# A hybrid decoder layer on eight cores: gate weights cached in bf16, contiguous merged pieces, new norm transpose banks, earlier table loads

**Profiler page.** How to read it: one execution, slowest core, us unless ns; L and a number is a source line. 1 busy time by engine, 2 the same in 40 slices (tenths; PEclk the granted TensorE clock), 3 DMA queues, 4 the chain that set the end, 5 groups by cost and what they waited for, 6 DMA issues and landing times.

```text
span 3833.8 us, 49832 instructions; the slowest of 8 cores (3816.7 to 3833.8 us)
## 1 busy us (share of the span) xinstructions
PE 3644.3 (95%) x18824; PEld 1726.7 (45%) x18824; DVE 1406.7 (37%) x2109; ACT 1032.8 (27%) x1657; POOL 242.7 (6%) x401
## 2 busy tenths in 40 slices
PE   6979899989999999979899999999998999999999
PEld 3434344444554445534444444444443444444444
DVE  3362244434333523312444444300124555554001
ACT  2421144314552456502222222100022222221000
POOL 0011000110001000000000000000000000000000
PEclk9989999999999999989999999999999999999999
DMA  9939975698549964497444444565883444354564
GB/s 181 142 54 175 169 130 91 124 185 141 96 70 177 163 117 86 79 203 169 82 73 79 76 76 79 121 139 119 177 191 83 83 69 85 67 87 88 110 124 107
DMA packets 88314, 447.45 MB, mean 117 GB/s; under 512 B 9104, under 2 KB 17552, under 8 KB 44560
## 3 DMA queue, kind: packets, MB, share of 16 engines
q0 software_dynamic: 47232, 339.76, 52.9%
q1 hardware_dynamic: 40704, 104.28, 8.8%
q10 hardware_dynamic: 144, 0.22, 0.0%
HBM read 742.03 MB, written 41.94 MB: 204 GB/s over the span
## 4 chain that ended last, share of the span: by engine, by line
PE 88%; DVE 4%; DMA 4%; issue 2%; ACT 1%; another core or an unknown queue 1%; POOL 0%; DVEq 0%; SPq 0%; ACTq 0%; POOLq 0%
PE ps L341 83%; PE ps L833 5%; DMA sb_big<-x 2%; DMA sb_scr<-sinT 1%; ACT sb_scr L344 1%; DVE sb_scr L347 1%; DVE sb_big L347 1%; DMA sb_wr<-w_c 1%; PE ps L396 1%; DVE sb_scr L356 0%; DVE sb_big L356 0%; DVE ps L356 0%; DVE sb_rr L703 0%; PE ps L664 0%
## 5 line engine op out<-in xcount | busy, mean ns | idle before, releaser
L341 PE MATMUL ps<-sb_big,sb_wr 128*128 128x512 bf16 x9216 | 2054.5, 381 | 5.3 <-ACT sb_big L344 2.5
L341 PEld LDWEIGHTS ps<-sb_big,sb_wr 128*128 128x128 bf16 x9216 | 896.4, 98 | 1050.5 <-issue 23.2
L341 PE MATMUL ps<-sb_wr,sb_big 128*128 128x512 bf16 x4864 | 1072.1, 383 | 40.1 <-DMA sb_big<-m_s 20.4
L341 PEld LDWEIGHTS ps<-sb_wr,sb_big 128*128 128x128 bf16 x4864 | 478.4, 99 | 618.9 <-issue 61.1
L356 DVE SCALAR_TENSOR_TENSOR sb_scr<-ps,sb_pp,sb_scr 128x1023 f32<-128x1023 f32 x352 | 451.2, 1282 | 564.0 <-ACT sb_scr L344 544.9
L344 ACT ACTIVATE sb_scr<-ps,sb_pp 128x1024 f32<-128x1024 f32 x176 | 212.0, 1204 | 933.3 <-PE ps L341 933.3
L344 ACT ACTIVATE sb_scr<-ps 128x512 bf16<-128x512 f32 (+3 forms) x768 | 375.0, 545 | 299.0 <-PE ps L341 288.3
L347 DVE TENSOR_TENSOR sb_scr<-ps,sb_scr 128x512 f32<-128x512 f32 x64 | 44.2, 692 | 553.6 <-PE ps L341 551.9
L833 PE MATMUL ps<-sb_big,sb_wr 128*128 128x512 bf16 x1024 | 230.5, 386 | 14.2 <-DMA sb_wr<-w_c 11.7
L344 ACT ACTIVATE sb_scr<-sb_big 128x512 bf16<-128x512 f32 (+2 forms) x101 | 69.9, 692 | 544.5 <-DVE sb_big L356 515.7
L341 PE MATMUL ps<-sb_scr,sb_big 128*128 128x512 bf16 (+3 forms) x640 | 184.6, 352 | 17.6 <-ACT sb_scr L344 11.1
(11 more groups left out here) (87 smaller groups left out, 1186.1 us busy)
## 6 DMA issues: line engine op xcount, KB each, us to landing
sb_wr<-w_c POOLq DMA_DIRECT2D x112, 1024.0 KB, 10.4
sb_wr<-w_up POOLq DMA_DIRECT2D x88, 1024.0 KB, 10.1
sb_wr<-w_t POOLq DMA_DIRECT2D x48, 1024.0 KB, 13.1
sb_wr<-w_dn POOLq DMA_DIRECT2D x40, 1024.0 KB, 11.6
sb_wr<-w_b POOLq DMA_DIRECT2D x32, 1024.0 KB, 10.4
sb_big<-x SPq DMA_DIRECT2D x32, 512.0 KB, 20.9
h_s<-sb_big SPq DMA_DIRECT2D x32, 512.0 KB, 12.0
sb_scr<-h_s SPq DMA_DIRECT2D x64, 256.0 KB, 12.9
```

Of the source, the lines that this page charges most:

```text
L341: S.add("pe", lambda e: e.matmul(out, lhsT=lhsT, rhs=rhs, start=start, stop=stop, **kw), reads=reads, writes=[PS(bank)])
```

**Old kernel.**

| What | Value |
|---|---|
| Time before, 3 runs | median 3850.5 us (3842.28 to 4335.85) |
| The profiled execution | 3835.38 us; its span 3833.8 us on the slowest core (3816.7 on the fastest) |
| PE busy | 3644.3 us, 95% of the span |
| DVE, ACT, POOL busy | 1406.7, 1032.8, 242.7 us |
| Chain that ended last | PE 88%, DVE 4%, DMA 4%, issue 2%, ACT 1% |
| Pieces of DMA in that chain | x 29.5 us (from 3 us), w_c 12.9 (398), sinT 49.7 (431), x 30.4 (792), w_c 13.8 (1220) |
| PE waits for DVE before a transpose (L396) | 55.7 us in 22 waits over the span, longest 6.7 |
| PE not busy from 380 to 500 us (end of merge 0, start of proj 1) | 17.2 us |
| PE not busy from 1680 to 1720 us (end of merge 3, start of wo 0) | 20.4 us, one wait for `sb_big<-m_s` |
| sinT and cosT loads, issue to landing | median 41.1 and 34.9 us for 256 KB |
| m_s stores, issue to landing | median 28.7 us for 512 KB |

**Task.**

```python
a = rms_norm(h, norm1_g)
q, k, v, u, sv, gates = jnp.split(a @ w_in, split_points, axis=-1)
q = apply_rope(rms_norm(q.reshape(..., 8, 2, 64), q_norm_g), cos, sin)   # k likewise
o = diff_attention(q, k, v, lam)              # causal, 8 heads, two softmaxes each
o = rms_norm(o, subln_g) * (1.0 - lam_init)
att_branch = o.reshape(bsz, seq, 1024) @ w_att_out
sgu = spatial_gating(gelu(u), gelu(sv), ...)  # layer norm, causal 128x128 mix per chunk
sgu_branch = sgu @ w_sgu_out
g_att, g_sgu = jnp.split(jax.nn.sigmoid(gates + b_gate), 2, axis=-1)
h = h + (g_att * att_branch + g_sgu * sgu_branch) @ w_out
c = rms_norm(h, norm2_g)
up = causal_dwconv(c @ w_up, conv_w, conv_b)
gate_ff, val_ff = jnp.split(up, 2, axis=-1)
h = h + (gelu(gate_ff) * val_ff) @ w_down
```

**Modification.** There are five edits.

- A DRAM tensor `c_s` gets bf16 copies of the eight `ga` slabs. They are written by eight DMAs from DRAM to DRAM with a cast, each issued by GpSimd just ahead of what follows the issue of one `gs` slab in tile 0 (`extra`). The `ga` loads of all four tiles then read the 1 MB copy (`wcached`) instead of the 2 MB float32 slab.
- The merged pieces lie 512 elements apart instead of 1024, so that the store to `m_s` reads 4 KB per partition in one piece instead of four pieces of 1 KB.
- In `wo`, the two halves of a chunk's transposes go to two PSUM banks instead of one, and `T2n(c - 2)` is recorded ahead of `rows(c)`.
- The rope tables of the next tile are loaded ahead of `merge` instead of after it; those of tile 0 are issued in `first_hook`. There, only one weight slab may be issued until the second chunk's hook has recorded all four norms.
- In tile 0, head 0, the causal mask is multiplied on GpSimd instead of VectorE.

```diff
--- before.py
+++ after.py
@@ -165,6 +165,7 @@
     sin_d = din("sinT", [128, SEQ])
     out_d = nc.dram_tensor("out", [SEQ, D], F32, kind="ExternalOutput").ap()
     h_d = nc.dram_tensor("h_s", [SEQ, D], F32, kind="Internal").ap()
+    c16_d = nc.dram_tensor("c_s", [8, 128, 4096], BF16, kind="Internal").ap()
     m_d = nc.dram_tensor("m_s", [NTILE, 128, 16, 512], BF16, kind="Internal").ap()
 
     S = Sched()
@@ -230,8 +231,8 @@
             return big[:, o:o + 1024].bitcast(F32), KB(o, 1024)
 
         def mg(j, t0, n):
-            o = O_TS + j * 1024
-            return big[:, o + t0:o + t0 + n], KB(o, 1024)
+            o = O_TS + j * 512 + t0
+            return big[:, o:o + n], KB(o, n)
 
         def vn(c, c0, n):
             o = O_TS + 12 * 1024 + c * 1024 + c0
@@ -279,8 +280,15 @@
 
         plan = []
 
+        dep = {}
+        extra = {}
+
         def wplan(tag, ap, kd, ncol):
             plan.append((tag, ap, kd, ncol))
+
+        def wcached(tag, k, kd, ncol):
+            dep[len(plan)] = [("c16", k)]
+            wplan(tag, c16_d[k], kd, ncol)
 
         for ti in range(NTILE):
             for b in range(4):
@@ -292,12 +300,14 @@
             for b in range(4):
                 wplan(f"sv{b}", wt_d[2 + b // 2, b % 2], 8, 512)
             for b in range(8):
+                if ti == 0:
+                    extra[len(plan)] = [(b, wc_d[12 + b, 0])]
                 wplan(f"gs{b}", wc_d[20 + b, 0], 16, 256)
             for b in range(4):
                 wplan(f"sgu{b}", wb_d[4 + b, 0], 8, 512)
             for g in range(4):
-                wplan(f"ga{2 * g}", wc_d[12 + 2 * g, 0], 16, 256)
-                wplan(f"ga{2 * g + 1}", wc_d[13 + 2 * g, 0], 16, 256)
+                wcached(f"ga{2 * g}", 2 * g, 16, 256)
+                wcached(f"ga{2 * g + 1}", 2 * g + 1, 16, 256)
                 wplan(f"att{g}", wb_d[g, 0], 8, 512)
         for t2 in range(2):
             for b in range(8):
@@ -311,17 +321,19 @@
                 wplan(f"dn{cb}_5", we_d[cb, 0], 4, 512)
 
         hold = {}
-        wst = dict(issued=0, next=0, released=[False] * len(plan))
-
-        def wpump(limit=None):
-            while wst["issued"] < (len(plan) if limit is None else limit):
+        wst = dict(limit=1, issued=0, next=0, released=[False] * len(plan))
+
+        def wpump():
+            while wst["issued"] < wst["limit"]:
                 n = wst["issued"]
                 if n >= NS and not wst["released"][n - NS]:
                     break
                 tag, src, kd, ncol = plan[n]
                 slot = n % NS
                 S.add("pool", lambda e, dst=wr[:, slot, 0:kd * ncol], src=src: e.dma_start(out=dst, in_=src),
-                      reads=hold.pop(n, []), writes=[("w", slot)], dma_key=("w", slot))
+                      reads=hold.pop(n, []) + dep.get(n, []), writes=[("w", slot)], dma_key=("w", slot))
+                for k, cs_ in extra.get(n, []):
+                    S.add("pool", lambda e, k=k, cs_=cs_: e.dma_start(out=c16_d[k], in_=cs_), reads=[], writes=[("c16", k)], dma_key=("c16", k))
                 wst["issued"] += 1
 
         def wacq(tag):
@@ -413,6 +425,12 @@
         tff = scr[:, TF_OFF:TF_OFF + 5120].bitcast(F32)
         cst, tk = x0(0)
         dma(pp[:], pp_d, [], ["pp"], "c0", eng="act")
+
+        def cs_load(ti, eng):
+            for i, (src, key) in enumerate(((cos_d, "cos"), (sin_d, "sin"))):
+                t, k = cs(i)
+                dma(t, src[:, ti * T:(ti + 1) * T], [], k, key, eng=eng)
+
         for c in range(4):
             t, k = x0(c)
             dma(t, x_d[c * 128:(c + 1) * 128, :], [], k, ("x0", c))
@@ -421,7 +439,7 @@
         S.add("pool", lambda e: e.memset(big[:, O_V:O_V + 128 * VH].rearrange("p (a b) -> p a b", b=VH)[:, :, 128:VH], 1.0),
               writes=[("v", j) for j in range(16)] + KB(O_V, 128 * VH))
         hold[0] = x0(0)[1]
-        wpump(1)
+        wpump()
         S.add("dve", lambda e: e.memset(col(sc, SC_EPS), EPS), writes=["sc_eps"])
         S.add("dve", lambda e: e.memset(col(sc, SC_NH), -0.5), writes=["sc_nh"])
         S.add("dve", lambda e: e.memset(sc[0:64, SC_M0:SC_M0 + 1], 1.0), writes=["sc_m"])
@@ -455,6 +473,8 @@
                     dma(cst[:, 0:1024], wT_d, x0(3)[1], KB(O_TS, 2048), "c3")
                     dma(cst[:, 1024:1280], lamb_d, [], KB(O_TS + 2048, 512), "c4")
                     dma(b2[:].rearrange("p a b -> p (a b)"), bs_d, [], ["b2"], "c2")
+                    cs_load(0, "sp")
+                    wst["limit"] = len(plan)
                     wpump()
             elif c == 0:
                 T1(3, 1, SL0[3])
@@ -766,7 +786,7 @@
                         act(p_[:, i, c0:512], ps[:, sb_, c0:512], AF.Exp, [PS(sb_)], [pk[i]])
                     if r >= 0:
                         trb = cm[:, TRI, :].unsqueeze(1).broadcast_to([128, 2, 128])
-                        tt(p_[:, :, c0:c0 + 128], p_[:, :, c0:c0 + 128], trb, ALU.mult, pk + ["cm"], pk)
+                        tt(p_[:, :, c0:c0 + 128], p_[:, :, c0:c0 + 128], trb, ALU.mult, pk + ["cm"], pk, eng="pool" if ti == 0 and hd == 0 else "dve")
                     fb["clock"] += 2 * (512 - c0) / 2.4
                     if j == 0 and hd == 0:
                         fill(16 * MM, True)
@@ -855,9 +875,9 @@
                     if g == 3 and ti < NTILE - 1 and q % 2 == 1:
                         T1(q // 2, 0)
                 wrel(n)
-                o = O_TS + 4 * g * 1024
-                dma(m_d[ti, :, 4 * g:4 * g + 4, :], big[:, o:o + 4096].rearrange("p (a b) -> p a b", a=4)[:, :, 0:512],
-                    KB(o, 4096), [("md", ti, g)], ("md", g))
+                o = O_TS + 4 * g * 512
+                dma(m_d[ti, :, 4 * g:4 * g + 4, :].rearrange("p a b -> p (a b)"), big[:, o:o + 2048],
+                    KB(o, 2048), [("md", ti, g)], ("md", g))
 
         def side_norm1(ti):
             tok = 4 * ti
@@ -913,13 +933,10 @@
         O_H = 16384
 
         for ti in range(NTILE):
-            tok0 = ti * T
-            c_, ck = cs(0)
-            s_, sk = cs(1)
-            dma(c_, cos_d[:, tok0:tok0 + T], [], ck, "cos")
-            dma(s_, sin_d[:, tok0:tok0 + T], [], sk, "sin")
             proj(ti)
             last = attention(ti)
+            if ti < NTILE - 1:
+                cs_load(ti + 1, "sp")
             merge(ti, side_norm1(ti + 1) if ti < NTILE - 1 else side_mix(), last)
 
         def hid(k, t0, n):
@@ -957,7 +974,7 @@
                 src, sk = stgs(c % 4)
                 for hf in range(2):
                     dst, dk = fT_dst(O_K, hf, c * 128)
-                    norm_T(src, sk, hf, c, dst, dk, PP_N2G)
+                    norm_T(src, sk, hf, (c if hf == 0 else (c + 1 if c < 7 else 6)), dst, dk, PP_N2G)
 
             def evac(cb, c):
                 t, tk_ = hh(c, cb * 512, 512)
@@ -996,9 +1013,9 @@
                             wrel(n0)
                         group(cb, 1, c, wk1, wv1)
                         evac(cb, c)
-                        rows(c)
                         if c >= 2:
                             T2n(c - 2)
+                        rows(c)
                     wrel(n1)
             return [lambda: T2n(6), lambda: T2n(7)]
 
```

**Forecast.** The prediction took PE, 95% busy, to bound the kernel. Its terms, 36 + 45 + 8 - 4 = 85 us off 3846, gave 3761 us, 8 times in 10 between 3728 and 3812.

**After the run.** The kernel now needs 3.5% less time.

The changed kernel takes 3713.0 and 3714.9 us, against 3842.3, 3850.0 and 3850.5 us for the kernel before: a ratio of 0.9653, 95% interval 0.9624 to 0.9681, faster by 3.5%. (Executions in which a whole die ran at a lower clock are left out, here and in all that follows.) I had predicted 3761 us, and my range ended at 3728: the direction was right, the gain was about 134 us (between the means) in place of 85.

A forecast was written before the change was run, and what follows sets the result against it.

The forecast's parts named there:

- PE sets this time, at 95% busy, so only its idle stretches can be won or lost: Whole kernel: PE, 95% busy, bounds the time, so a change can win or lose only where PE stands idle.
- the transposes: Last column block of both output products: PE's waits for VectorE, 20.8 and 22.7 us, shrink by 36 us.
- the merge ends: Ends of the merges, held by DMA: PE loses an estimated 60 us there, of which 45 us return.
- I estimate 60 us in all, of which 45 return: Ends of the merges: estimate from three windows and those beside them, with earlier sine table and 4 KB stores included.
- the copies: First attention: eight copies at 6.5 us each need 52 us, about fit into idle DMA share, and cost 4 us.
- the start: Start of the kernel: holding back three weight slabs that compete with the first slab gives about 8 us.
- The edges: Output products' transposes: the part of the 20.8 and 22.7 us of waits left standing when 36 us were taken off.
- eight slabs of fewer bytes: Merges: a slab takes 3.7 us of DMA instead of 6.5, so eight give back about 22 us a merge.
- a rival at 3900 us: First attention: copies taking 30 us instead of 6.5 delay gate slabs and hold PE some 140 us; no chance of its own.

**Why the time came out lower than predicted.**

The change won 122.4 us between the two profiled executions. 56.8 us of it came from the norm transposes, by the second PSUM bank, and 65.9 us at the ends of the four merges, where traffic had overfilled the DMA engines and held up x, the tables and GpSimd's weight issues; there the bf16 cache wins all of it with either the contiguous store or the earlier rope tables beside it, and the contiguous store alone, in the kernel before, won 35.5 us between profiled spans.

**The step that failed: "PE sets this time, at 95% busy, so only its idle stretches can be won or lost."** I held PE's busy time fixed and, for the transposes, added up waits alone. PE's busy time fell by 28.3 us for the same 18824 instructions: 13.9 us in the transposes, 12.3 at the merge ends, 2.5 in the first attention. By the trace's record of the granted clock PE worked 80.8 us at 1.2 GHz before and 27.9 us after; half of the difference, 26.5 us, is what the clock gave back. A wait of 3 to 4 us cost more than itself, because some of the matmuls after it ran at a lower clock. The timeline of PE in the kernel before, in its first norm transposes:

```profile
1827.12 3.62 PE L341 MATMUL ps<-sb_wr,sb_big 128*128 128x512 bf16 x16
...
1834.24 0.61 PE L396 MATMUL ps<-sb_cm,sb_big 128*128 128x128 bf16 x8 [3.06 <-DVE sb_big L347]
1834.68 5.30 PE L341 MATMUL ps<-sb_wr,sb_big 128*128 128x512 bf16 x16
```

and two windows of 10 us there (busy and count of PE, PEld, DVE, ACT, POOL; granted clock, DMA share, GB/s):

```profile
1820.00:1830.00 10.00, 6.94 (x41) 3.38 (x40) 3.40 (x5) 2.72 (x3) 0.55 (x1) 0.91 0.13 52
1830.00:1840.00 10.00, 6.94 (x40) 3.26 (x39) 3.40 (x5) 2.72 (x3) 0.55 (x1) 0.83 0.13 52
```

Sixteen matmuls take 3.62 us at full clock; after the second wait they took 5.30 us, and the granted clock of the windows from 1800 to 1840 us was 0.83 to 0.91, so some of the time was spent at 1.2 GHz. With one bank in the changed kernel, waits of 1.5 to 1.6 us stayed before every second half and the clock stayed at 1.00: the transposes of one `wo` (the stretch from the first of them to the matmul after the last) took 45.3 us in place of 32.5, and 11.7 of these 12.8 us were waits.

**A second step failed beside it: "I estimate 60 us in all, of which 45 return".** That estimate for the merge ends counted the matmuls that were missing from windows, so the lower clock was already in it. Letting only three quarters of it return had no row behind it, and all of it returned.

Term by term, the spans give 20.8 us more than forecast for the transposes, 20.9 more for the merge ends, 2.5 more for the copies, 6.3 less for the start and 0.5 less for the rest: 122.4 in place of 85. Some 10 us more come from the base: I subtracted from 3846 us, while the profiled execution of the kernel before took 3835.

**The transposes: forecast 36 us, measured 56.8.** The mechanism was as I put it: half 1 waits for the bank that half 0 filled, and the read of half 0 stands behind row sums. The timeline of VectorE in the kernel before shows the order:

```profile
1815.68 0.16 DVE L949 TENSOR_REDUCE sb_stt<-sb_stt 128x1 f32<-128x4 f32 x1 [0.92 <-ACT sb_scr L344]
1815.94 0.15 DVE L353 TENSOR_SCALAR sb_stt<-sb_stt 128x1 f32<-128x1 f32 x1
1816.05 1.23 DVE L347 TENSOR_TENSOR sb_big<-ps,sb_pp 128x1024 bf16<-128x1024 bf16 x1
1818.13 1.23 DVE L347 TENSOR_TENSOR sb_big<-ps,sb_pp 128x1024 bf16<-128x1024 bf16 x1 [0.86 <-PE ps L396]
```

The transposes of half 0 were issued at 1813.80, and the read of their bank began at 1816.05, behind a sum that had waited for ScalarE; half 1 could start only when that read was over, and then VectorE in turn waited for half 1. In the changed kernel PE writes both halves in one go:

```profile
1750.68 1.06 PE L408 MATMUL ps<-sb_cm,sb_big 128*128 128x128 bf16 x16
1751.58 3.62 PE L353 MATMUL ps<-sb_wr,sb_big 128*128 128x512 bf16 x16
```

The waits that went are about 43 us (20.8 and 22.7 us in the two stretches' windows and one of 1.5 us behind the first, less two of 1.0 us that stayed); of the other 14 us some 12 are clock, and some 2 come from running sixteen transposes in one go (1.06 us) instead of twice eight (0.61 us each). The edges kept 2 us, where I had left 7.5. Of the two edits the bank counts for more: with the old order and two banks the kernel took 3714 us as well, and the two stretches lost only 4.9 of the 56.8 us; with the new order and one bank it took 3736 us, and they lost 25.6. So the order alone takes away a little more than half of the loss, the bank alone nine tenths. The Trainium skill, PSUM — Partial Sum Buffer, section Summary: rules for kernel authors, says to target a different bank where PSUM is read while a matmul runs. The rule names no price; in this case two banks took a stretch from 45.3 to 32.5 us.

**The merge ends: forecast 45 us of an estimated 60, measured 65.9.** The place was right; the discount from 60 to 45 was wrong. The single waits there sum to 53.9 us (2.6, 4.6, 9.8, 9.5, 7.0 and 20.4), and some 12 us are matmuls at the lower clock. The profiled core had lost the most: on five other cores of the same two executions the gain there is 56 to 62 us. The chain of causes was longer than "eight slabs of fewer bytes". The timeline of ScalarE and GpSimd in the kernel before, near the end of merge 0:

```profile
395.13 1.91 ACT L344 ACTIVATE sb_stg<-sb_big 128x2048 bf16<-128x2048 f32 x1 [12.86 <-DMA sb_big<-x]
...
397.54 0.56 POOL L347 TENSOR_TENSOR sb_stt<-sb_stt,sb_sc 128x1 f32<-128x1 f32 x1 [21.83 <-DVE sb_stt L353]
398.10 1.59 POOL L323 DMA_DIRECT2D sb_wr<-w_c  x1
399.68 0.54 POOL L323 DMA_DIRECT2D sb_wr<-w_b  x1
400.21 0.54 POOL L323 DMA_DIRECT2D sb_wr<-w_t  x1
```

The window of the kernel before that holds this (columns as above, in 20 us):

```profile
380.00:400.00 20.00, 17.45 (x78) 7.66 (x77) 1.88 (x3) 3.84 (x5) 2.46 (x3) 0.96 0.69 129
```

The timeline of GpSimd in the changed kernel:

```profile
384.37 0.56 POOL L359 TENSOR_TENSOR sb_stt<-sb_stt,sb_sc 128x1 f32<-128x1 f32 x1 [8.91 <-DVE sb_stt L365]
384.97 1.53 POOL L333 DMA_DIRECT2D sb_wr<-c_s  x1
388.75 0.54 POOL L333 DMA_DIRECT2D sb_wr<-w_b  x1 [2.24 <-PE ps L853]
```

Before, x was issued at 365.9 and landed at 395; the row norm's power on GpSimd, which waits for it, stood 21.8 us idle, and the weight issues stand behind that power in GpSimd's order, so three slabs left together at 398 to 400 us and PE ran out of weights. Meanwhile the DMA engines, full until 380 us (1.03), fell to a share of 0.69. After, the power came at 384.4, with a wait of 8.9 us, and the two slabs behind it left 13 and 11 us earlier, though the merge began at the same time (332.6 and 332.8 us).

What made x, the sine table and `m_s` late was the full DMA engines together with the small pieces of the store, which shares SyncE's queue with them. The two are no sum of parts. With the strided store put back and the cache and early tables kept, nothing was lost (3714 us): the DMA share from 360 to 400 us is 0.70 to 0.79, and the median store lands in 11.5 us. With the store alone made contiguous in the kernel before, at a DMA share still of 1.0 from 340 to 460 us, 35.5 us were won between profiled spans and some 50 in the timed executions, since the store landed in 13.9 us in place of 28.7 and the three large waits vanished. With the cache left out of the changed kernel, 18 us came back. With the tables late again, nothing came back (3710 us). So the cache does all of it, given the early tables; the store does the larger part where the cache is missing; the early tables did nothing that the others had not done. Whether the cache would also do all without the early tables and with the strided store was not run. It stays open: five of the sixteen strided stores still took 27.5 to 33.7 us with the cache, and late tables would stand behind such stores.

The Trainium skill, DMA: Bandwidth & Descriptors, section Queues, rings and completion order, says that each DMA engine takes turns between the queues that it has work for, a packet at a time. By that, fewer and larger pieces on SyncE's queue would get through a backlog of weights sooner; the landing of the same 512 KB in 13.9 us in place of 28.7 agrees with it. The page of the profile counts 40704 packets in the hardware queues before and 34560 with the 4 KB pieces, 6144 fewer: 16 stores of 128 partitions with three pieces less each. No run here shows the turns themselves, so this link is argued, not shown.

**The start: forecast 8 us, measured 1.7.** I expected the first slab earlier, since three others no longer compete. It came at 25.1 us instead of 23.6. It was issued 2.2 us later (9.3 instead of 7.1 us, behind the first quarter of x), and from issue to landing it took 15.7 us where it had taken 16.3, so the other three slabs had hardly held it. That x holds it is likely, not shown. The last quarter of x did land earlier (its square starts at 26.9 instead of 32.7 us), but the second slab is now issued only behind the fourth norm's power at 33.2 us, and the DMA share from 20 to 40 us fell to 0.73. What was won on x was given back on weights. The five kernels that undo one other part, with the same start, reached the first q/k matmul at 64.9 to 67.3 us; the kernel before reached it at 68.5, and at 69.1 with the contiguous store, so the gain is 1 to 4 us.

**The copies: charged 4 us, measured 1.5, within the scatter.** Kernels with the copies ran the first attention in 143.2 to 147.9 us, those without them in 144.2 to 145.9. I had priced a rival at 3900 us: a copy takes 30 us instead of 6.5 and the gate slabs behind it hold PE. Half of it came about. The DMA issues of the changed kernel:

```profile
sb_wr<-c_s POOLq DMA_DIRECT2D x32, 1024.0 KB, 7.5
...
c_s<-w_c POOLq DMA_DIRECT2D x8, 1024.0 KB, 39.8
...
m_s<-sb_big SPq DMA_DIRECT2D x16, 512.0 KB, 10.5
```

A copy landed after 39.8 us, and seven of the eight gate slabs issued among the copies after 21.0 to 44.5 us, where they had taken 10 to 11. But by the times at which their slots came free again, they landed 3 to 24 us before PE needed them. Only a slab of the SGU output product behind them came late, and PE waited for it once, 2.4 us. So the copies did hold the slabs; the four slots of the ring were just enough. From the summed DMA shares of 160 to 300 us (66 us of full engines more than before, over eight copies) a copy costs about 8 us of the engines, not 6.5, and the share there is now 0.90 to 1.16.

**What to carry to other kernels.**

Price a wait of PE by what follows it as well: compare the length of the matmul groups behind it with that of undisturbed groups, and add the difference to the wait. Where DMA engines are at a share of 1, look for what is late behind what, down to an engine that issues prefetches in order behind a computation that waits for a load; then the cheapest repair may be the layout of a store, and several repairs of the same overload don't add up. For a chain of transpose, read-out and transpose, give the halves two banks; with that done, the order of the sums around them cost 2.4 us a stretch here. And a discount on an estimate is a term of the sum: it needs a row of its own.

**What the runs showed of the hardware that I had not expected.**

- Waits of 1.5 to 1.6 us between groups of 16 matmuls left the granted clock at 1.00 (2.4 GHz), while waits of 3.0 to 4.1 us took it to 0.83 to 0.91 in most windows of 10 us, at the same work.
- At a DMA share of 1.0 the store of 512 KB landed in 13.9 us as 4 KB pieces and in 28.7 us as 1 KB pieces; with the cached weights the 1 KB pieces took 11.5 us in the median, but five of sixteen stores still 27.5 to 33.7 us.
- The kernel before spread from 3829 to 3861 us between executions, the changed one from 3713.0 to 3714.9. Between cores the spread sits at the merge ends: on the six cores whose matmuls are all on record, these four stretches (from the start of a merge to the next attention, at last to the transposes) took 929.7 to 939.6 us together before and 873.6 us after, on each of the six. That they also make the spread between executions is likely, not shown.
